# A hybrid encoder block on one core: wide forms first, turns ascending, sums' banks opened one product later, and the tail's waits split by halves

## The chip, the core and the metric

The kernel runs on one core of a Trainium2 chip. The metric is the device time of one execution in microseconds (us). Of each kernel several executions are timed; one more, profiled by the hardware, gives the trace from which all rows below come.

## What is computed

One layer (sequence 256, width 1024, float32) of an encoder: a norm, one input projection whose columns feed a differential attention and a Hyena convolution, an output projection with residual; then a router that picks 4 of 32 experts for each token, the experts, a residual, a gated embedding and a last norm. Cut to what matters here:

```python
top_logit, top_e = lax.top_k(logits, TOP_K)          # 4 of 32 for each of 256 tokens
top_w = jax.nn.softmax(top_logit, axis=-1)
def expert_block(args):
    e, idx = args
    xb = tok_pad[idx]
    g = jnp.minimum(xb @ w_gate[e] + b_gate[e], SWIGLU_LIMIT)
    u = jnp.clip(xb @ w_up[e] + b_up[e], -SWIGLU_LIMIT, SWIGLU_LIMIT)
    a = (u + 1.0) * (g * jax.nn.sigmoid(SWIGLU_ALPHA * g))
    return a @ w_down[e] + b_down[e]
...
h = h + moe_ffn(...)
e = rms_norm(p[i] @ w_ple[i], g_ple[i])
gate = jax.nn.sigmoid(h @ w_ple_gate[i] + b_ple_gate[i])
h = h + gate * e
return rms_norm(h, g_final)
```

## The kernel before

All five engines are programmed by hand, each with its own instruction stream and with semaphores between them. The order on each engine is the order of the code; there is no scheduler.

**The head.** TensorE (PE) runs the projections, attention, convolution and router. Meanwhile SyncE (SP) has put the weights of the first expert (six chunks of 2 MB: two each of gate, up and down) and the first three chunks of the second into a ring of nine places. The ring is then full until the first expert's chunks have been used.

**The experts.** Tokens are sorted into blocks of at most 64 by expert; here 31 experts get tokens, in 36 blocks. A loop over blocks (variable `b`, nested in laps of four) runs on PE, VectorE (DVE) and ScalarE (ACT). A block's gate and up products are made at the end of the iteration before it (block 0's ahead of the loop). One iteration of PE, for block b: if b is 1 or more, `scatter` adds the previous block's result into the four "sums' banks" (PSUM banks 0 to 3); two value loads from a table; transposes of the selection (L1049); the first part of `gather` of the next block's tokens (L948); transposes of the activations (L1057 or L1062); the rest of the gather; the down product of block b (`down` L1012, or `down_narrow` L1003); two value loads; `open_biases` (L968, or the narrow L984); and the gate and up products of block b+1 (`gate_up` L976, or `gate_up_narrow` L992).

A block of more than 32 tokens uses the *wide* form, a smaller one the *narrow* form. In addition an expert's weights stand in one of three rotations of the ring, the *turn* (0, 1, 2); the first expert has turn 0. So the down product and the gate and up product each stand six times in PE's code, three turns of either form, and branches hop over the five that aren't wanted. 25 blocks here are narrow and 11 wide; blocks 0 and 1 both belong to the first expert, are both wide and have turn 0.

The sums' banks are started by `open_sums` (L940): four matmuls that put the experts' down biases, weighted, into banks 0 to 3. Before the change these stand between the products of block 0 and the loop.

**SP's queue.** Each further chunk waits for `used` (a count of products that are done with a chunk, so that its place in the ring is free) and for the chunk before it at the same position to have landed. The first chunk that has to wait for a place, chunk 3 of the second expert, needs the seventh count of `used`: the first product (`gate_up(0, ...)`) of block 1. Ahead of it in SP's program stand two small loads, `bple` and `gple` (0.5 MB each), which wait for `opened`, the count of `open_sums`, because they overwrite the biases that `open_sums` reads.

**The tail.** Behind the loop PE scatters the last block (`scatter(s["scat"])`), DVE adds the banks onto `h`, PE transposes `h` (`turn_h2`, L1110), ACT and DVE each copy one half of the transposes to `hT`, and `final_gate` multiplies them by `w_ple_gate`, in five pieces (L1127). That weight is loaded in two halves, `wpg[0]` (used by k = 0 to 3) and `wpg[1]` (k = 4 to 7).

## Time and profile before

| | |
|---|---|
| time, median of 3 runs | 1151.17 us (1149.32 to 1152.02) |
| the profiled execution's own time | 1151.75 us |
| its span, first to last instruction | 1149.9 us |
| PE busy | 960.9 us (84% of the span) |
| DVE / ACT busy | 249.2 us / 257.0 us (22% each) |
| DMA moved | 420.64 MB, mean 366 GB/s |
| chain that ended last, by engine | DMA 50%, PE 42%, DVE 4%, issue 2%, ACT 2% |

The span is cut into what the profile calls busy and idle time of each engine. "issue" is time in which an engine waited for nothing that the profile shows. A matmul of float32 appears as two MATMUL rows (and two LDWEIGHTS rows, PEld) each; "x64" is 64 such rows. "PEclk" is the granted clock of TensorE as a share of 2.4 GHz.

### The profile page before, as it was taken

Reading aid. Unit: us, or ns where it says so; the run is one execution under the profiler, and the core shown is the slowest. Engines: PE = TensorE matmul, PEld = TensorE weight load, DVE = VectorE, ACT = ScalarE, POOL = GpSimd, SP = SyncE. Lnnn points to the kernel's source line nnn. Section 1 sums busy time; section 2 is a strip of 40 time slices with the busy share of each in tenths; the row PEclk is TensorE's granted clock in tenths of the full one; section 3 lists DMA queues with packets and bytes.
Section 4 is the critical chain, followed back from the end, with each engine's and each line's share of the span. In section 5 each row is a group of like instructions: output and inputs, shape, how many; then the busy total and the mean of one; then the engine's idle time right before and its main releaser. Section 6 shows DMA issues by size and latency. Waiting matters only on the chain.

```text
span 1149.9 us, 19125 instructions
## 1 busy us (share of the span) xinstructions
PE 960.9 (84%) x6700; PEld 425.3 (37%) x6701; DVE 249.2 (22%) x579; ACT 257.0 (22%) x397; POOL 30.7 (3%) x18
## 2 busy tenths in 40 slices
PE   7999999899996789999976666786667668999687
PEld 6667645334342233433322222232222223443234
DVE  2432765112121111211211111110101101111125
ACT  3113313113122111321221111121111111122115
POOL 0060102000000000000000000000000000000000
PEclk9999999999998899999988787898878879999889
DMA  9952235199999999999999999999999999999960
GB/s 330 384 227 74 96 146 220 40 400 430 429 428 429 429 429 429 429 429 427 427 429 429 428 429 429 429 429 429 429 429 429 429 429 429 428 428 429 428 251 37
DMA packets 35371, 420.64 MB, mean 366 GB/s; under 512 B 4951, under 2 KB 6264, under 8 KB 10648
## 3 DMA queue, kind: packets, MB, share of 16 engines
q1 hardware_dynamic: 35352, 420.37, 87.2%
q8 instruction: 14, 0.23, 0.1%
q14 instruction: 5, 0.04, 0.0%
HBM read 419.31 MB, written 1.05 MB: 366 GB/s over the span
## 4 chain that ended last, share of the span: by engine, by line
DMA 50%; PE 42%; DVE 4%; issue 2%; ACT 2%; SPq 0%; DVEq 0%; ACTq 0%
DMA ring<-in_w_up 49%; PE bank L976 8%; PE bank L660 6%; PE bank L1012 6%; PE bank L992 5%; PE bank L827 2%; PE bank L1003 2%; PE bank L948 2%; PE bank L958 1%; PE bank L649 1%; PE bank L1127 1%; PE bank L709 1%; PE bank L799 1%; PE bank L1062 1%; DMA cols<-in_cols 1%
## 5 line engine op out<-in xcount | busy, mean ns | idle before, releaser
L992 PE MATMUL bank<-ring,work 128*32 128x512 f32 x1600 | 237.7, 753 | 128.6 <-DMA ring<-in_w_up 127.3
L976 PE MATMUL bank<-ring,work 128*64 128x512 f32 x704 | 158.2, 600 | 15.3 <-DMA ring<-in_w_up 7.2
L992 PEld LDWEIGHTS bank<-ring,work 128*32 128x32 f32 x1600 | 65.2, 134 | 284.4 <-issue 284.0
L1482 DVE TENSOR_SCALAR work<-bank 64x512 f32<-64x512 f32 x25 | 17.1, 683 | 467.7 <-PE bank L992 467.7
L1003 PE MATMUL bank<-ring,work 128*32 128x512 f32 x800 | 91.0, 595 | 3.4 <-issue 3.0
L585 ACT ACTIVATE work<-work 64x512 f32<-64x512 f32 x25 | 15.8, 633 | 344.6 <-DVE work L1483 344.6
L976 PEld LDWEIGHTS bank<-ring,work 128*64 128x64 f32 x704 | 50.1, 138 | 115.3 <-issue 89.9
L1012 PE MATMUL bank<-ring,work 128*64 128x512 f32 x352 | 78.0, 595 | 7.7 <-issue 7.7
L958 PE MATMUL bank<-work 64*128 64x512 f32 x288 | 71.5, 615 | 1.9 <-issue 1.9
L660 PE MATMUL bank<-ring 128*128 128x256 f32 x320 | 72.4, 385 | 0.0
L948 PE MATMUL bank<-small,work 128*128 128x64 bf16 x1776 | 71.3, 198 | 0.8 <-DVE small L1375 0.8
L948 PEld LDWEIGHTS bank<-small,work 128*128 128x128 bf16 x1776 | 68.4, 117 | 3.3 <-DVE small L1375 1.6
L660 PEld LDWEIGHTS bank<-ring 128*128 128x128 f32 x320 | 60.9, 193 | 11.8 <-issue 3.8
L1467 DVE TENSOR_SCALAR work<-bank 128x512 f32<-128x512 f32 x11 | 7.6, 692 | 211.4 <-PE bank L976 211.2
L593 ACT COPY work<-bank 128x512 f32<-128x512 f32 x36 | 21.1, 586 | 136.8 <-PE bank L1012 69.9
L591 ACT ACT_TABLE_LOAD x36 | 46.2, 1283 | 0.6
L1012 PEld LDWEIGHTS bank<-ring,work 128*64 128x64 f32 x352 | 25.1, 137 | 52.0 <-issue 51.8
L958 PEld LDWEIGHTS bank<-work 64*128 64x128 f32 x288 | 24.8, 186 | 49.8 <-issue 49.8
L1003 PEld LDWEIGHTS bank<-ring,work 128*32 128x32 f32 x800 | 24.0, 109 | 49.8 <-issue 49.4
L578 ACT ACTIVATE work<-work 128x512 f32<-128x512 f32 x11 | 6.9, 630 | 154.2 <-DVE work L1467 154.2
L585 ACT ACT_TABLE_LOAD x25 | 32.1, 1283 | 20.2 <-issue 20.2
L1127 PE MATMUL bank<-ring,work 128*128 128x512 f32 (+1 forms) x80 | 29.6, 532 | 1.4 <-DVE work L1500 1.4
(273 smaller groups left out, 698.1 us busy)
## 6 DMA issues: line engine op xcount, KB each, us to landing
ring<-in_w_gate SPq DMA_DIRECT2D x62, 2048.0 KB, 28.8
ring<-in_w_up SPq DMA_DIRECT2D x62, 2048.0 KB, 29.2
ring<-in_w_down SPq DMA_DIRECT2D x62, 2048.0 KB, 29.2
ring<-in_w_in SPq DMA_DIRECT2D x5, 2048.0 KB, 18.7
ring<-in_w_out SPq DMA_DIRECT2D x1, 4096.0 KB, 16.8
ring<-in_w_ple_gate SPq DMA_DIRECT2D x2, 2048.0 KB, 33.8
ring<-in_w_in SPq DMA_DIRECT2D x2, 1024.0 KB, 9.2
h<-in_x SPq DMA_DIRECT2D x2, 512.0 KB, 3.8
```

What stands on the lines that cost most here:

```text
L585: sc.activation(sg[0:SLOTS], g[0:SLOTS], ACT.Sigmoid, scale=ALPHA).then_inc(s["sg"], 1)
L591: sc.copy(xg, ps[6][:]).then_inc(s["gxs"], 1)
L593: sc.copy(y, ps[7][:]).then_inc(s["ye"], CHUNKS)
L660: m = pe.matmul(half(6 + b, c), w, aT[:, k], start=k == 0, stop=k == KD - 1)
L827: m = pe.matmul(ps[(0, 2, 6, 7)[n]][:], mixT[:, k, P * (n // 2):P * (n // 2) + P], wout[:, k, 512 * (n % 2):512 * (n % 2) + 512], start=k ...
L948: m = pe.matmul(ps[6][:, SLOTS * k:SLOTS * k + SLOTS], tok3[n][:, i, 512 * (k // 4) + k % 4:512 * (k // 4) + 512:4], sel[:, i], start=i + ...
L958: m = pe.matmul(ps[2 * i + hh][:], selT[r, P * i:P * i + P], y[r, :], start=False, stop=False, skip_group_check=True)
L976: m = pe.matmul(ps[bk][64 * hh:64 * hh + 64, :], xg[:, SLOTS * k:SLOTS * k + SLOTS], w[:, j, 512 * hh:512 * hh + 512], start=False, stop=k ...
L992: m = pe.matmul(ps[4][NARROW * q:NARROW * q + NARROW, :], xg[:, SLOTS * k:SLOTS * k + NARROW], (wg, wu)[q // 2][:, j, 512 * (q % 2):512 * ...
L1003: m = pe.matmul(ps[7][NARROW * q:NARROW * q + NARROW, :], actT[:, at:at + NARROW], w[:, j, 512 * hh:512 * hh + 512], start=c == 4 and j < ...
L1012: m = pe.matmul(ps[7][64 * hh:64 * hh + 64, :], actT[:, at:at + SLOTS], w[:, j, 512 * hh:512 * hh + 512], start=c == 4 and j == 0, stop=c ...
L1127: m = pe.matmul(bank, hT[:, k, P * i:P * i + P], wpg[k // 4][:, k % 4, cs], start=k == 0, stop=k == KD - 1)
```

## The change

Five edits. (1) In the loop on PE, at both products, the wide form stands ahead of the narrow one, and within each form the turns stand 0, 1, 2 and no longer 2, 1, 0. (2) `open_sums` moves from ahead of the loop into the iteration of block 0, behind its down product. (3) SP waits for the table and loads its register ahead of the wait for `opened` and of the two small loads. (4) In the tail, PE transposes each half of `h` as soon as that half is added, each half of `w_ple_gate` has its own semaphore, and the waits of the first gate product stand inside the branch, ahead of k = 0 and of k = 4. (5) DVE copies the first row tile's transposes before it adds the second row tile.

```diff
--- before.py
+++ after.py
@@ -240,8 +240,9 @@
             "d_cols", "d_flt", "d_rope", "d_dft", "d_dec", "d_rw"))
         d_x = [sem(f"d_x{i}") for i in range(TI)]
         d_win = [sem(f"d_win{n}") for n in range(6)]
-        d_wout, d_ple, d_bdn, d_gains, d_tail, d_wpg = (sem(n) for n in (
-            "d_wout", "d_ple", "d_bdn", "d_gains", "d_tail", "d_wpg"))
+        d_wout, d_ple, d_bdn, d_gains, d_tail = (sem(n) for n in (
+            "d_wout", "d_ple", "d_bdn", "d_gains", "d_tail"))
+        d_wpg = [sem("d_wpg0"), sem("d_wpg1")]
         d_bias, d_win0b = sem("d_bias"), sem("d_win0b")
         d_w = [sem(f"d_w{c}") for c in range(CHUNKS)]
         names = ("V Y total a aTe aTs aTt aTv cnt conv dT dTs df dout en eraw ers essq estd ew ex f1 fa fd fdif "
@@ -328,13 +329,12 @@
             for c in range(3):
                 sp.wait_ge(d_w[c], 16)
                 load_first(1, c)
+
+            sp.wait_ge(s["tabr"], 4)
+            before = sp.value_load(table[0:1, TE:TE + 1], min_val=0, max_val=CHUNKS * NB)
             sp.wait_ge(s["opened"], 4)
             sp.dma_start(bple, a["b_ple_gate"][0:1, :].to_broadcast([P, D])).then_inc(d_tail, 16)
             sp.dma_start(gple, a["g_ple"][0:1, :].to_broadcast([P, D])).then_inc(d_gains, 16)
-
-
-            sp.wait_ge(s["tabr"], 4)
-            before = sp.value_load(table[0:1, TE:TE + 1], min_val=0, max_val=CHUNKS * NB)
             for c in range(3, CHUNKS):
                 sp.wait_ge(s["used"], before + (c - 2))
                 sp.wait_ge(d_w[c], 16)
@@ -362,7 +362,7 @@
                     for n in range(2):
                         sp.wait_ge(s["used"], earlier + (5 + n))
                         sp.dma_start(wpg[n], a["w_ple_gate"][0, 512 * n:512 * n + 512].rearrange("(j p) n -> p j n", p=P)
-                                     ).then_inc(d_wpg, 16)
+                                     ).then_inc(d_wpg[n], 16)
             sp.wait_ge(s["scat"], 1)
             sp.dma_start(gfin, a["g_final"].rearrange("(a n) -> a n", a=1).to_broadcast([P, D])).then_inc(d_tail, 16)
             for i in range(TI):
@@ -1029,8 +1029,6 @@
                 for step in between:
                     step()
             pe.wait_ge(s["tabr"], 4)
-            for n in range(4):
-                open_sums(n)
             blocks = pe.value_load(table[0:1, TE + NE - 1:TE + NE], min_val=0, max_val=CHUNKS * NB)
             with pe.Fori(0, NB, LAP) as lap:
                 with pe.If(lap * CHUNKS <= blocks):
@@ -1065,47 +1063,50 @@
                             gather(range(AHEAD, KD))
                             pe.wait_ge(s["sTs"], b + 1)
                             pe.wait_ge(s["aTe"], b + 1)
+                            with pe.If(form <= 2):
+                                for t in range(3):
+                                    with pe.If(form == t):
+                                        for c in range(4, CHUNKS):
+                                            pe.wait_ge(d_w[c], loaded + 16)
+                                            down(c, wslot[slot_of(t, c)])
+                                pe.wait_ge(s["gxs"], b + 1)
                             with pe.If(form >= 3):
-                                for t in (2, 1, 0):
+                                for t in range(3):
                                     with pe.If(form == t + 3):
                                         for c in range(4, CHUNKS):
                                             pe.wait_ge(d_w[c], loaded + 16)
                                             down_narrow(c, wslot[slot_of(t, c)])
                                 pe.wait_ge(s["gxs"], b + 1)
-                            with pe.If(form <= 2):
-                                for t in (2, 1, 0):
-                                    with pe.If(form == t):
-                                        for c in range(4, CHUNKS):
-                                            pe.wait_ge(d_w[c], loaded + 16)
-                                            down(c, wslot[slot_of(t, c)])
-                                pe.wait_ge(s["gxs"], b + 1)
+                            with pe.If(b <= 0):
+                                for n in range(4):
+                                    open_sums(n)
                             with pe.If(b * CHUNKS + 1 <= blocks):
                                 loaded_ = pe.value_load(table[0:1, bass.ds(b + (TB + 1), 1)], min_val=0, max_val=16 * NX)
                                 form_n = pe.value_load(table[0:1, bass.ds(b + (TR + 1), 1)], min_val=0, max_val=5)
                                 pe.wait_ge(s["gxs"], b + 2)
                                 pe.wait_ge(s["onehot"], b + 2)
+                                with pe.If(form_n <= 2):
+                                    open_biases()
+                                    for t in range(3):
+                                        with pe.If(form_n == t):
+                                            for c in range(4):
+                                                pe.wait_ge(d_w[c], loaded_ + 16)
+                                                gate_up(c, wslot[slot_of(t, c)])
+                                    pe.wait_ge(s["gxs"], b + 1)
                                 with pe.If(form_n >= 3):
                                     open_biases_narrow()
-                                    for t in (2, 1, 0):
+                                    for t in range(3):
                                         with pe.If(form_n == t + 3):
                                             for c in (0, 2):
                                                 pe.wait_ge(d_w[c], loaded_ + 16)
                                                 pe.wait_ge(d_w[c + 1], loaded_ + 16)
                                                 gate_up_narrow(c, wslot[slot_of(t, c)], wslot[slot_of(t, c + 1)])
                                     pe.wait_ge(s["gxs"], b + 1)
-                                with pe.If(form_n <= 2):
-                                    open_biases()
-                                    for t in (2, 1, 0):
-                                        with pe.If(form_n == t):
-                                            for c in range(4):
-                                                pe.wait_ge(d_w[c], loaded_ + 16)
-                                                gate_up(c, wslot[slot_of(t, c)])
-                                    pe.wait_ge(s["gxs"], b + 1)
                             pe.wait_ge(s["gxs"], b + 1)
 
             def turn_h2(i):
-                pe.wait_ge(s["h2"], 2 * i + 2)
                 for n in range(2):
+                    pe.wait_ge(s["h2"], 2 * i + n + 1)
                     for k in range(4):
                         m = pe.transpose(ps[4 + 2 * i + n][:, P * k:P * k + P],
                                          h[:, i, P * (4 * n + k):P * (4 * n + k) + P], ident)
@@ -1115,15 +1116,18 @@
             pe.wait_ge(s["ye"], blocks + CHUNKS)
             scatter(s["scat"])
             turn_h2(0)
-            pe.wait_ge(d_wpg, 32)
-            pe.wait_ge(s["h2Ts"], 1)
-            pe.wait_ge(s["h2Tv"], 1)
 
             def final_gate(n, wpg):
 
                 i, cs = PIECES[n]
                 bank = ps[n][:, 0:cs.stop - cs.start]
                 for k in range(KD):
+                    if n == 0 and k == 0:
+                        pe.wait_ge(d_wpg[0], 16)
+                        pe.wait_ge(s["h2Ts"], 1)
+                    if n == 0 and k == 4:
+                        pe.wait_ge(d_wpg[1], 16)
+                        pe.wait_ge(s["h2Tv"], 1)
                     m = pe.matmul(bank, hT[:, k, P * i:P * i + P], wpg[k // 4][:, k % 4, cs],
                                   start=k == 0, stop=k == KD - 1)
                 m.then_inc(s["gate"], 1)
@@ -1491,11 +1495,11 @@
                                               ALU.mult).then_inc(s["onehot"], 1)
 
 
-            for n in range(4):
-                dve.wait_ge(s["scat"], n // 2 + 1)
-                hp = h[:, n // 2, 512 * (n % 2):512 * (n % 2) + 512]
-                dve.tensor_tensor(hp, ps[n][:], hp, ALU.add).then_inc(s["h2"], 1)
-            for i in range(TI):
+            for i in range(TI):
+                dve.wait_ge(s["scat"], i + 1)
+                for n in range(2):
+                    hp = h[:, i, 512 * n:512 * n + 512]
+                    dve.tensor_tensor(hp, ps[2 * i + n][:], hp, ALU.add).then_inc(s["h2"], 1)
                 dve.wait_ge(s["h2T"], 2 * i + 2)
                 dve.tensor_copy(hT[:, 4:8, P * i:P * i + P], ps[5 + 2 * i][:].rearrange("p (k t) -> p k t", k=4)
                                 ).then_inc(s["h2Tv"], 1)
```

**Order, place 1: from block 0's last product ahead of the loop to its first transposes.** On PE, before; L976 is the last gate/up product of block 0, L940 `open_sums`, L1034 the load of the block count, L958 the scatter inside `if b >= 1`, L1049 the transposes of the selection:

```order
L976 MATMUL bank<-ring,work 64x512 x8
L940 MATMUL bank<-work,pwT 128x512 x4
L1034 TENSOR_LOAD table
L1034 ISA x2
L1035 UNCONDITIONAL_BRANCH
...
L958 MATMUL bank<-work 128x512 x4
...
L1049 MATMUL bank<-cols,work 128x128 x2
```

The same place in the changed kernel (line numbers two lower from here on):

```order
L976 MATMUL bank<-ring,work 64x512 x8
L1032 TENSOR_LOAD table
L1032 ISA x2
L1033 UNCONDITIONAL_BRANCH
...
L958 MATMUL bank<-work 128x512 x4
...
L1047 MATMUL bank<-cols,work 128x128 x2
```

The four matmuls of `open_sums` no longer stand between block 0's products and its transposes.

**Order, place 2: from the down product to the first wide gate/up product.** On PE, before, from the turn-0 wide down product (L1012) on; every L992 row is a narrow gate/up product of one turn, and every L976 row a wide one, in turns 2, 1, 0:

```order
L1012 MATMUL bank<-ring,work 64x512 x16
L1077 UNCONDITIONAL_BRANCH
L1075 UNCONDITIONAL_BRANCH
...
L984 MATMUL bank<-bias,rt 32x512 x4
...
L992 MATMUL bank<-ring,work 32x512 x32
...
L968 MATMUL bank<-bias,rt 64x512 x4
...
L976 MATMUL bank<-ring,work 64x512 x32
```

In the changed kernel, from the turn-0 wide down product on (L1003 is the narrow down product; the L976 row is turn 0, and the narrow gate/up forms come behind it):

```order
L1012 MATMUL bank<-ring,work 64x512 x16
L1068 UNCONDITIONAL_BRANCH
...
L1003 MATMUL bank<-ring,work 32x512 x16
...
L940 MATMUL bank<-work,pwT 128x512 x4
...
L968 MATMUL bank<-bias,rt 64x512 x4
L1091 COMPARE_AND_BRANCH
L1093 REGISTER_ALU
L976 MATMUL bank<-ring,work 64x512 x32
```

Between block 0's down product and block 1's gate/up product, PE's code before holds three narrow and two wide gate/up products that are hopped over (5 x 32 = 160 matmuls); now it holds two wide and three narrow down products (5 x 16 = 80 matmuls), and `open_sums`, which is run. The 160 matmuls now stand behind block 1's gate/up product, up to the end of the loop's body.

**Order, place 3: the tail.** On PE, before, from the last scatter on, with the semaphores that each row waits for:

```order
L958 MATMUL bank<-work 128x512 [waits s_ye]
L958 MATMUL bank<-work 128x512 x3
L1110 MATMUL bank<-cols,h 128x128 [waits s_h2]
L1110 MATMUL bank<-cols,h 128x128 x7
L1132 COMPARE_AND_BRANCH [waits s_h2Tv,s_h2Ts,d_wpg]
L1127 MATMUL bank<-ring,work 128x512 x8
```

And in the changed kernel, from the second half of the first transposes on:

```order
L1111 MATMUL bank<-cols,h 128x128 [waits s_h2]
L1111 MATMUL bank<-cols,h 128x128 x3
L1136 COMPARE_AND_BRANCH
L1131 MATMUL bank<-ring,work 128x512 [waits s_h2Ts,d_wpg0]
L1131 MATMUL bank<-ring,work 128x512 x3
L1131 MATMUL bank<-ring,work 128x512 [waits s_h2Tv,d_wpg1]
L1131 MATMUL bank<-ring,work 128x512 x3
```

The branch no longer waits, the first four matmuls of the gate wait for ACT's copy and the first half of the weight alone, and the other four for DVE's copy and the second half.

## Rows read from the trace of the kernel before

**Rows 1.** The page: the span, DMA in 40 slices, the instruction queue (packets, MB, share).

```profile
span 1149.9 us, 19125 instructions
...
DMA  9952235199999999999999999999999999999960
...
q8 instruction: 14, 0.23, 0.1%
```

**Rows 2.** The chain that ended last, 206 to 240 us: start, us, what.

```profile
206.48 3.63 PE bank L940 x8
210.10 0.37 PE bank L1049 x2
...
213.71 7.09 PE bank L1012 x32
...
221.23 3.18 issue
224.41 15.65 PE bank L976 x64
```

**Rows 3.** SP's own issues in order of time: start, us, queue.

```profile
210.50 0.43 SPq L333 DMA_DIRECT2D work<-in_g_ple  x1
229.80 0.33 SPq L312 DMA_DIRECT2D ring<-in_w_up  x1
...
249.64 0.34 SPq L354 DMA_DIRECT2D ring<-in_w_up  x1
```

**Rows 4.** DMA from 219 to 232 us, in 40 slices.

```profile
GB/s 0 0 0 0 0 0 0 50 0 0 0 0 0 0 0 0 0 50 0 0 0 0 0 0 0 0 0 0 50 0 0 0 0 0 0 0 454 202 151 252
...
q8 instruction: 3, 0.05, 1.4%
```

**Rows 5.** DMA from 240 to 1110 us, every queue that moved anything: packets, MB, share.

```profile
q1 hardware_dynamic: 26390, 372.05, 100.6%
q14 instruction: 1, 0.01, 0.0%
```

**Rows 6.** Windows: us, busy (x rows) PE, PEld, DVE, ACT, POOL, PEclk, DMA share, GB/s.

```profile
224.40:228.30 3.90, 3.88 (x10) 1.23 (x12) 0.00 (x0) 0.00 (x0) 0.00 (x0) 0.56 0.03 8
...
1109.00:1110.50 1.50, 1.09 (x8) 0.86 (x8) 1.50 (x4) 0.50 (x1) 0.00 (x0) 1.00 0.87 284
...
1111.80:1113.50 1.70, 1.70 (x3) 0.94 (x4) 0.00 (x0) 0.00 (x0) 0.00 (x0) 0.65 0.04 10
1113.50:1115.50 2.00, 2.00 (x3) 0.69 (x3) 0.00 (x0) 0.00 (x0) 0.00 (x0) 0.50 0.00 0
```

**Rows 7.** DVE, last step of a wide block's activation, blocks 0 and 1.

```profile
208.57 0.69 DVE L1473 TENSOR_TENSOR work<-work 128x512 f32<-128x512 f32 x1
...
242.16 0.69 DVE L1473 TENSOR_TENSOR work<-work 128x512 f32<-128x512 f32 x1
```

**Rows 8.** PE's idle time before a wide down product of turn 0, of turn 2.

```profile
245.95 7.09 PE L1012 MATMUL bank<-ring,work 128*64 128x512 f32 x32 [0.93 <-issue]
...
452.59 7.09 PE L1012 MATMUL bank<-ring,work 128*64 128x512 f32 x32 [0.40 <-issue]
```

**Rows 9.** The tail in order of time.

```profile
1105.04 0.59 ACT L593 COPY work<-bank 128x512 f32<-128x512 f32 x1 [2.89 <-PE bank L1003]
1106.79 1.99 PE L958 MATMUL bank<-work 64*128 64x512 f32 x8 [1.87 <-issue]
...
1107.96 2.48 DVE L1497 TENSOR_TENSOR h<-bank,h 128x512 f32<-128x512 f32 x4 [8.81 <-PE bank L958]
1109.31 1.09 PE L1110 MATMUL bank<-cols,h 128*128 128x128 f32 x8 [0.53 <-DVE h L1497]
1110.00 0.59 ACT L598 COPY work<-bank 128x512 f32<-128x512 f32 x1 [4.38 <-PE bank L1110]
...
1111.80 8.82 PE L1127 MATMUL bank<-ring,work 128*128 128x512 f32 x16 [1.40 <-DVE work L1500]
1120.45 1.04 PE L1110 MATMUL bank<-cols,h 128*128 128x128 f32 x8
```

## The prediction

> **What bounds the kernel now.** I read first the page's slices, then the chain of waits in order of time, then SP's own issues, then windows of the two ends. The slices show DMA at nine tenths or more from the ninth slice to the last but two [rows 1], and from 240 to 1110 us the data queue is busy 100.6% of the time, with 372.05 MB moved in 870 us, 428 GB/s [rows 5]. So a chunk of 2 MB (2.097 million bytes) takes 4.9 us, and the weights run as one stream without a hole. The reader is to see two things in this. Work that PE does in the loop costs nothing as long as SP's loads are issued before the stream runs dry. And the time is the sum of three parts: when the stream starts, its length, which no edit touches (the same bytes), and what comes behind its last chunk. The change can act at the two ends alone.
>
> The stream starts with SP's issue at 229.80 [rows 3]; its data flow from slice 37 of 40, 219 + 36 x 0.325 = 230.7 us [rows 4]. That issue waits for the first product of block 1, which PE begins at 224.41. Ahead of it the chain is PE's alone: `open_sums` 3.63 us, transposes and gather, the down product at 213.71 for 7.09 us, an idle 3.18 us, then the product [rows 2].
>
> **The head, part by part.**
>
> *`open_sums` out of the way of block 0.* In block 1 the activation's last step ends at 242.16 + 0.69 = 242.85 [rows 7] and the down product starts at 245.95 [rows 8], 3.10 later. In block 0 that step ends at 208.57 + 0.69 = 209.26 [rows 7], long hidden behind `open_sums` (to 210.10) and what follows it. Without it the down product can start at 209.26 + 3.10 = 212.36. The scatter is no obstacle, as block 0 has none. Of the 3.10, 0.93 is idle time of a turn-0 wide form, which stands behind all hops; turn 2, two hops sooner, idles 0.40 [rows 8]. The new order puts turn 0 of the wide form behind no hop, so its idle is 0.40 at most and 0 at least: the start is between 211.4 and 211.8, or 212.4 if the hops don't matter. I take 211.8, 1.9 us earlier than 213.71.
>
> *Behind the down product.* It ends at 218.9. Now `open_sums` stands here: 3.63, then 0.43 for the biases (220.80 to 221.23, as the down product ends 7.09 after 213.71), so the product of block 1 starts at 222.95 if nothing else idles. Before, 3.18 us were idle here, though all inputs were there. Rows 4 show what happened: the instruction queue, idle as a rule, moved single packets at about 221.4, in that gap, and at 224.7, right behind it, and between 240 and 1110 it moved none [rows 5]; in the whole run it moved 14, 0.23 MB, so some 16 KB each [rows 1]. I read this as code that PE had not yet held: the hop over 160 matmuls of forms not wanted ran into code that had to be brought, once. Now only 80 matmuls are hopped over, and `open_sums` and a product of 7.09 us give cover for it. I price the gap at 0; its other bound is 3.18 again.
>
> *The clock.* Behind that gap PE ran 3.90 us at a granted clock of 0.56 [rows 6], between its two levels of 1.2 and 2.4 GHz, which lost 3.90 x 0.44 = 1.7 us. It had been idle for 3.18 us before. Without the gap I count no loss. So the first piece of the product takes 229.80 - 224.41 - 1.7 = 3.7 us, and SP issues at 222.95 + 3.7 = 226.65: 3.1 us earlier than 229.80.
>
> *SP's queue.* The loads `bple` and `gple` now wait until 222.5 for `opened`, and the weights' first load stands behind them. Their 1 MB is worth 2.5 us at 428 GB/s and has 4.2 us until 226.65; before, they were issued by 210.93 [rows 3]. I charge 0.2 us for overlap, bounds 0 and 2.5. The table's load ahead of that wait costs nothing: SP is waiting anyway.
>
> *Where the stall goes next.* The fifth load of the stream was issued at 249.64 [rows 3], when the four before it had 230.7 + 4 x 4.9 = 250.3 to run; with the 0.9 from issue to flow the stream was about 0.3 us short. This load waits for the first half of block 1's down product. That product moves by 3.1 (start and clock) and by the shorter hop, at least 0.5, so by 3.6, and has 0.5 more room than the stream's shift. But the 160 matmuls not wanted now stand behind block 1's product, so their code is brought there. PE has a product of 14 us in hand while this happens, against 7 before; I take 0.5 us of stall, bounds 0 and 3.2. The room takes it. Later blocks hop within code that PE holds: the wide ones gain about 0.5, the narrow ones lose about as much, and all that is under the stream.
>
> Head: -3.1 + 0.2 = **-2.9 us**.
>
> **The tail.** The last scatter begins at 1106.79 and its rows end at 1108.78; DVE's four adds take 2.48, so 0.62 each, the first done at 1107.96 + 0.62 = 1108.58. PE transposed from 1109.31 because it waited for two adds; now it starts at 1108.8. ACT's copy began 0.69 behind the transposes' start and takes 0.59 [rows 9]: hT's first half is there at 1110.1, and the gate starts at about 1110.2 instead of 1111.80, -1.6 us. DVE's copy of the other half ends at 1110.8, ahead of k = 4, which comes 3.4 us after k = 0. `w_ple_gate` had landed by 1111.80 and moves ahead with the stream. The last exit from the loop, 1106.79 - 1105.04 - 0.59 = 1.16 us of idle behind ACT's copy, I leave as it is: one hop less, one compare more.
>
> The clock again: it is 1.00 from 1109.0 to 1110.5 and 0.65 and 0.50 from 1111.8 to 1115.5, behind 1.40 us of idle time [rows 6, 9]. That costs 1.7 x 0.35 + 2.0 x 0.5 = 1.6 us. A gate that starts at 1110.2, with 0.3 us of idle before it, starts on the high level and I take it to stay there: another -1.6, bounds 0 and -1.6. All that follows hangs on the second transposes at 1120.45, so it moves with them, DVE's new order (copy ahead of the second adds) included: those adds are wanted 7 us later.
>
> Tail: **-3.2 us**. Sum: -6.1. Against the profiled execution's own 1151.75 this gives 1145.65; the median of the runs is 0.6 below that execution, and I say **1145.4 us**.
>
> **Rivals.** A measurement of this kernel tells about 0.2%, 2.3 us, from no change.
>
> *The gate starts cold all the same.* For it speaks that PE is mostly idle from 1105 to 1110. Then the tail gives 1.6: 1151.5 - 2.9 - 1.6 = 1147.0.
>
> *The code's price moves with the code.* The gap of 3.18 and its slow clock stay, but nothing worse: the head gives nothing, the tail 3.2: about 1148.3. Against it: 80 matmuls are hopped over, not 160.
>
> The Trainium skill's page "Runtime: NRT & Kernel Launch", section "Instruction fetch mechanics", has a stronger form of this: a taken branch to code outside a window of two pages of 16 KiB must fetch it before going on. By that, PE would pay at hops in every pass of the loop, whichever order the forms have, and only the tail would gain: 1148.3 too. The trace disagrees: no packet on PE's side in 870 us [rows 5], and hops of 0.40 to 0.93 us [rows 8].
>
> *Nothing arrives.* Another chain sets the end, or the head's gain is lost to the fifth load's wait and the gate starts late: 1150.
>
> *Slower: the fetch is paid twice, behind `open_sums`.* If the gap stays in front of block 1's product, that starts at 218.9 + 3.63 + 0.43 + 3.18 = 226.1 on the low clock, and SP issues at 226.1 + 5.4 = 231.5, 1.7 late. If the 160 matmuls then stall PE by another 3.2 ahead of block 1's down product, the fifth load is late by 2.9 more. Head +4.6, tail -1.6: 1154.5. It decides once both stalls together pass some 5 us. Against it speaks that the second has 14 us of cover.
>
> **Chances and range.** My forecast 0.52 (own range 1143.6 to 1147.0); cold gate 0.16; the price of the code moves 0.13, of which 0.02 by the page's rule; nothing arrives 0.10; slower 0.09. Faster by over 0.2% means under 1148.9: the first two and most of the third, 0.78. Within: 0.13. Slower: 0.09. The range runs from 1143.3 (the bounds at their good ends, 1144.5, less 1.2 of the 1.85 by which the lowest run lies under the median) to 1149.6 and leaves out the slower case and part of "nothing arrives".
>
> **What would show it.** `open_sums` behind the down product, that at about 211.8; idle time ahead of block 1's first product under 1 us and clock 1.00 there; SP's first ring load at about 226.7; no hole in DMA near 250; the last gate's start 1.6 ahead of its old distance to the scatter, with clock 1.00. Wrong would be: a gap of 3 us moved behind the down product or behind block 1's product; a hole in the stream; a gate that starts below full clock.

## The result, and the profile after

| | before | changed |
|---|---|---|
| median, timed side by side (10 runs each) | 1151.33 us (1149.32 to 1152.24) | 1154.28 us (1150.67 to 1155.44) |
| ratio to before, 95% interval | | 1.0027 [1.0019, 1.0036] |
| profiled execution: its own time, span | 1151.75 us, 1149.9 us | 1152.66 us, 1150.9 us |

The change made the kernel about 3 us slower; the forecast was 1145.4 us and faster. A second set of 12 runs of the changed kernel gave 1.0026 [1.0014, 1.0038].

The page of the changed kernel, with the lines that answer to [rows 1]:

```profile
span 1150.9 us, 19161 instructions
...
DMA  9961335189999999999999999999999999999970
GB/s 321 370 249 74 108 135 220 49 352 430 429 428 429 430 428 429 428 428 427 428 428 428 429 429 428 428 429 428 428 428 428 428 428 428 427 428 428 429 283 37
...
q8 instruction: 14, 0.23, 0.1%
```

The picture is that of before: one stream from the ninth slice on, and again 14 packets of code. The difference sits in a few microseconds. The chain of waits of the changed kernel, which answers to [rows 2] (start, us, what; left out are steps of the gather and of the activation):

```profile
188.37 0.55 PE bank L968 x4
...
207.42 0.70 DVE work L1477
...
208.58 1.12 PE bank L1060 x4
...
211.31 7.44 PE bank L1012 x32
218.75 3.63 PE bank L940 x8
222.37 0.97 PE bank L968 x4
223.34 15.01 PE bank L976 x64
238.35 4.21 issue
242.57 3.54 PE bank L958 x8
```

Three things are to be seen. The idle 3.18 us ahead of block 1's product (L976) are gone. `open_sums` (L940) now stands in the chain with its full 3.63 us. And behind block 1's product there is a new idle time, 4.21 us, which this view calls "issue", and behind it a scatter (L958) of 3.54 us; at full clock the same scatter takes 1.92 (gate_turns, below).

SP's issues, which answer to [rows 3]:

```profile
222.78 0.43 SPq L337 DMA_DIRECT2D work<-in_g_ple  x1
228.10 0.33 SPq L313 DMA_DIRECT2D ring<-in_w_up  x1
...
252.53 0.34 SPq L354 DMA_DIRECT2D ring<-in_w_up  x1
```

The first load is issued 1.7 us earlier than before (229.80), but the fifth 2.9 us later (249.64): 24.4 us behind the first instead of 19.8. The four chunks in flight are worth 4 x 4.9 = 19.6 us, so the stream cannot bridge that. DMA from 245 to 260 us in 40 slices, of the changed kernel and then of the kernel before:

```profile
DMA  6999969979954122100000991767989997989969
...
DMA packets 307, 4.44 MB, mean 296 GB/s; under 512 B 36, under 2 KB 36, under 8 KB 36
```

```profile
DMA  9996998969969999992999998959999889797998
...
DMA packets 429, 6.24 MB, mean 416 GB/s; under 512 B 48, under 2 KB 48, under 8 KB 48
```

Here 1.80 MB are missing, 4.2 us at 428 GB/s. From 262 to 1110 us the stream is full again (363.01 MB, queue 100.6% busy), so nothing gives them back.

TensorE's clock in both places (columns as in [rows 6]):

```profile
205.40:208.50 3.10, 1.03 (x20) 0.92 (x20) 2.80 (x5) 0.89 (x2) 0.00 (x0) 1.00 0.02 5
208.50:211.30 2.80, 2.72 (x36) 2.58 (x38) 0.00 (x0) 1.54 (x2) 0.00 (x0) 0.54 0.00 0
...
222.40:226.00 3.60, 3.60 (x12) 1.18 (x14) 0.00 (x0) 0.00 (x0) 0.00 (x0) 0.53 0.70 196
...
238.30:242.50 4.20, 0.05 (x2) 0.00 (x0) 2.83 (x5) 0.63 (x1) 0.00 (x0) 1.00 1.01 415
242.50:246.00 3.50, 3.43 (x8) 1.03 (x8) 0.00 (x0) 0.00 (x0) 0.00 (x0) 0.55 0.97 412
```

PE works 1.03 of the 3.10 us before 208.5, since it now waits for the activation with nothing to do, and then runs near 1.2 GHz; near 1.2 GHz again behind `open_sums`; and again behind the 4.21 us of idle time. Only of the last place do the other runs show that the idle time goes with the low clock (see the point on the head's gain).

**Where the idle time comes from.** The branches of PE's sequencer have rows of their own in the trace. The lines below give the line, how often it ran, its shortest, median and longest time in ns, and its first and last start in us. They are those of the kernel before, opened_only, the changed kernel, order_only and hop_128; the experiments are described below:

```profile
L1099 PEldq COMPARE_BRANCH  x30: 63/206/3222, 220.6 to 1014.0; - x30
L1099 PEldq COMPARE_BRANCH  x30: 66/206/3202, 219.6 to 1014.6; - x30
L1096 PEldq COMPARE_BRANCH  x60: 76/169/6612, 234.8 to 1095.7; - x60
L1095 PEldq COMPARE_BRANCH  x60: 67/169/7182, 231.7 to 1093.6; - x60
L1104 PEldq COMPARE_BRANCH  x51: 76/169/5377, 231.5 to 1091.7; - x51
```

The longest is in each the first to run. In the changed kernel it is the hop over the narrow gate and up forms (L1096): it begins at 234.83, when 3.52 us of block 1's product are still to run, and takes 6.61 us. Some 1.1 us of further branches and register loads follow. So 6.61 - 3.52 + 1.13 = 4.22 us are left over, which is the idle time seen. Between the row's start and its end the two packets of code move.

The tail in order of time, which answers to [rows 9]:

```profile
1107.15 0.58 ACT L593 COPY work<-bank 128x512 f32<-128x512 f32 x1 [2.64 <-PE bank L1003]
...
1109.44 3.43 PE L958 MATMUL bank<-work 64*128 64x512 f32 x8 [2.41 <-issue]
...
1112.81 1.29 PE L1111 MATMUL bank<-cols,h 128*128 128x128 f32 x8
...
1113.69 0.59 ACT L598 COPY work<-bank 128x512 f32<-128x512 f32 x1 [5.96 <-PE bank L1111]
...
1114.42 7.11 PE L1131 MATMUL bank<-ring,work 128*128 128x512 f32 x16 [0.33 <-ACT work L598]
```

The gate is warm (7.11 us instead of 8.82) and is released by ACT's copy alone, as forecast. But the scatter ahead of it takes 3.43 instead of 1.99, so it starts 4.98 us behind the scatter's start, as before (5.01).

**One ruler for all runs.** The part before block 0's first product varies by 2 us from execution to execution, without the change touching it (that product's biases start at 189.45 before, at 188.30 in the changed kernel and at 190.40 in dead_code). So the table counts from that row, in us, in the profiled executions; the names are those of the experiments below. "Up to gate" runs from PE's start on the last `w_up` chunk to the end of the first gate piece.

| kernel | first load | fifth behind first | last w_up chunk | up to gate | span |
|---|---|---|---|---|---|
| before | 40.35 | 19.84 | 900.24 | 30.93 | 1149.9 |
| changed | 39.80 | 24.43 | 905.16 | 28.07 | 1150.9 |
| changed, again | 39.73 | 24.67 | 905.00 | 28.08 | 1152.4 |
| order_only | 35.71 | 25.64 | 902.13 | 29.29 | 1150.0 |
| opened_only | 37.85 | 19.84 | 900.31 | 31.04 | 1150.4 |
| tail_only | 38.70 | 19.84 | 899.27 | 27.27 | 1146.0 |
| gate_turns | 35.98 | 19.87 | 897.67 | 29.07 | 1145.0 |
| narrow_gate_first | 39.86 | 19.08 | 902.28 | 28.09 | 1148.6 |
| dead_code | 39.76 | 24.79 | 905.49 | 27.89 | 1153.1 |
| order_tail | 35.42 | 25.73 | 901.22 | 26.73 | 1147.1 |
| hop_128 | 35.90 | 25.03 | 901.11 | 29.84 | 1149.2 |
| down_mixed | 37.22 | 19.04 | 898.24 | 26.50 | 1143.4 |
| tail_turns | 35.93 | 19.86 | 896.22 | 27.46 | 1141.8 |
| tail_turns, again | 36.41 | 19.85 | 897.20 | 27.73 | 1144.2 |

The fifth load shows which kernels have the hole near 250 us: it comes 19 to 20 us behind the first where the stream has none, over 24 where it has. The table isn't exact to a microsecond: tail_only has the head of the kernel before, and its first load still comes 1.65 us earlier, as the kernel before was profiled with the low clock there [rows 6] and tail_only was not (its product took 13.95 us instead of 15.65). And it doesn't give the whole time: narrow_gate_first has no hole near 250, yet its last chunk is 2.0 us later than before. Some 2 us of that are smaller holes later on (62.64 MB from 434 to 581 us against 62.92 before, 63.77 from 900 to 1050 against 64.33); why PE falls behind there stays open.

### The profile page after: what moved, and what is told of

It reads as the page before. It is cut to its first block, busy times and chain, and to the rows that moved or that the text cites. A ratio compares the mean times of both kernels' runs of the same rounds, so it can differ in the third digit from the quotient of the medians.

```text
span 1150.9 us, 19161 instructions
## 1 busy us (share of the span) xinstructions
PE 966.0 (84%) x6700; PEld 439.7 (38%) x6701; DVE 249.1 (22%) x579; ACT 256.7 (22%) x397; POOL 30.7 (3%) x18
## 4 chain that ended last, share of the span: by engine, by line
DMA 49%; PE 42%; DVE 4%; issue 2%; ACT 2%; SPq 0%; DVEq 0%; ACTq 0%
DMA ring<-in_w_up 47%; PE bank L976 9%; PE bank L992 6%; PE bank L1012 6%; PE bank L660 6%; PE bank L1003 3%; PE bank L827 2%; PE bank L948 2%; PE bank L958 2%; PE bank L649 1%; DMA ring<-in_w_down 1%; PE bank L709 1%; PE bank L799 1%; PE bank L1131 1%; DMA cols<-in_cols 1%
## 5 line engine op out<-in xcount | busy, mean ns | idle before, releaser
L992 PE MATMUL bank<-ring,work 128*32 128x512 f32 x1600 | 239.7, 758 | 118.4 <-DMA ring<-in_w_up 116.6
L992 PEld LDWEIGHTS bank<-ring,work 128*32 128x32 f32 x1600 | 65.7, 135 | 276.3 <-issue 275.8
L976 PE MATMUL bank<-ring,work 128*64 128x512 f32 x704 | 158.0, 599 | 12.2 <-DMA ring<-in_w_up 7.1
L1003 PE MATMUL bank<-ring,work 128*32 128x512 f32 x800 | 91.0, 595 | 8.7 <-issue 7.9
L976 PEld LDWEIGHTS bank<-ring,work 128*64 128x64 f32 x704 | 57.7, 138 | 104.4 <-issue 69.9
L1012 PE MATMUL bank<-ring,work 128*64 128x512 f32 x352 | 79.0, 597 | 4.0 <-issue 3.6
L958 PE MATMUL bank<-work 64*128 64x512 f32 x288 | 74.5, 638 | 6.6 <-issue 6.6
L1012 PEld LDWEIGHTS bank<-ring,work 128*64 128x64 f32 x352 | 30.9, 138 | 43.5 <-issue 36.6
L958 PEld LDWEIGHTS bank<-work 64*128 64x128 f32 x288 | 25.5, 190 | 54.8 <-issue 54.8
L1003 PEld LDWEIGHTS bank<-ring,work 128*32 128x32 f32 x800 | 24.3, 109 | 55.4 <-issue 55.4
L827 PE MATMUL bank<-ring 128*128 128x512 f32 x64 | 28.4, 595 | 0.0
```

Source lines behind the costliest of these rows:

```text
L827: m = pe.matmul(ps[(0, 2, 6, 7)[n]][:], mixT[:, k, P * (n // 2):P * (n // 2) + P], wout[:, k, 512 * (n % 2):512 * (n % 2) + 512], start=k ...
L958: m = pe.matmul(ps[2 * i + hh][:], selT[r, P * i:P * i + P], y[r, :], start=False, stop=False, skip_group_check=True)
L976: m = pe.matmul(ps[bk][64 * hh:64 * hh + 64, :], xg[:, SLOTS * k:SLOTS * k + SLOTS], w[:, j, 512 * hh:512 * hh + 512], start=False, stop=k ...
L992: m = pe.matmul(ps[4][NARROW * q:NARROW * q + NARROW, :], xg[:, SLOTS * k:SLOTS * k + NARROW], (wg, wu)[q // 2][:, j, 512 * (q % 2):512 * ...
L1003: m = pe.matmul(ps[7][NARROW * q:NARROW * q + NARROW, :], actT[:, at:at + NARROW], w[:, j, 512 * hh:512 * hh + 512], start=c == 4 and j < ...
L1012: m = pe.matmul(ps[7][64 * hh:64 * hh + 64, :], actT[:, at:at + SLOTS], w[:, j, 512 * hh:512 * hh + 512], start=c == 4 and j == 0, stop=c ...
```

## The experiments

Ratios are to the kernel before, timed on the same chip, with 95% intervals. First the parts, one at a time.

**The order alone (edit 1).** Both products get the order of the changed kernel; `open_sums` stays ahead of the loop. Shown is the down product, cut; the wide form's old place, further down, goes, and the gate and up products change alike.

```diff
+                            with pe.If(form <= 2):
+                                for t in range(3):
...
                             with pe.If(form >= 3):
-                                for t in (2, 1, 0):
+                                for t in range(3):
...
```

> The kernel before with edit 1 alone (forms and turns at both products). Theory A, code brought once per hop: the 3.18 us of idle time ahead of block 1's product is gone and SP's first ring load comes some 4 to 5 us earlier, but 4 us of idle time stand behind that product, the fifth load of the stream comes when it did before (about 249) and the time is that of before within 1 us. Theory B, the new order costs at every pass (25 narrow blocks of 36 hop further): no idle time of 4 us in one place, slower by 2 us or more.

Measured: 1.0017 [1.0006, 1.0027]. Its chain of waits:

```profile
206.31 3.63 PE bank L940 x8
...
212.58 7.09 PE bank L1012 x32
219.67 1.23 issue
220.90 0.62 PE bank L968 x4
221.52 13.73 PE bank L976 x64
235.25 4.80 issue
240.06 3.79 PE bank L958 x8
```

The order takes the 3.18 us away (1.23 are left) and brings the first load forward by 4.64 us, some 1.7 of it by the full clock (13.73 us for the product instead of 15.65); and it brings 4.80 us of idle time behind block 1's product. So both the gain and the loss at the head belong to edit 1.

**The move of `open_sums` alone (edits 2 and 3).**

```diff
-            for n in range(4):
-                open_sums(n)
...
+                            with pe.If(b <= 0):
+                                for n in range(4):
+                                    open_sums(n)
...
```

> The kernel before with edits 2 and 3 alone (open_sums behind block 0's down product, SP's waits). Theory A: the hop over 160 matmuls stays ahead of block 1's product, but open_sums' 3.6 us now cover it; that product starts about 1 us earlier and at full clock, SP's first ring load at about 227, no idle time of over 1 us behind that product, time 2 to 3 us under before. Theory C, the damage comes from SP's queue (two loads of 0.5 MB right ahead of the stream): the first ring load or the stream behind it is late, time 1 us or more over before.

Measured: 1.0007 [0.9995, 1.0018], not the 2 to 3 us under before that I expected. The head went as expected: no idle time behind the down product, none behind block 1's; the first load comes 2.50 us earlier. The stalled branch is there all the same, and as long as before (3.20 us against 3.22, L1099 above). But it begins at 219.64, with 4.4 us still to run, nearly all `open_sums` and biases, and those cover it whole; in the kernel before 0.6 us were left to run, and 3.18 showed. Yet the last chunk lands where it did (900.31 against 900.24). Of the 2.50 us, 0.8 are a hole between 434 and 581 us, where PE paces the stream (busy 18.0 to 19.9 of every 20 us from 430 to 570 in the kernel before); 62.59 MB moved there against 62.92; where the rest goes isn't settled.

**The tail alone (edits 4 and 5).**

```diff
-                pe.wait_ge(s["h2"], 2 * i + 2)
                 for n in range(2):
+                    pe.wait_ge(s["h2"], 2 * i + n + 1)
...
```

> The kernel before with edits 4 and 5 alone (the tail). Head as before. Theory A: from the last scatter's start to the gate's start 3.4 us and no longer 5.0, if the clock is high through it, and the first gate piece in 7 us and no longer 8.8: time 1.6 to 3.2 us under before. If the gain of the tail was only luck of the clock in one execution: within 1 us of before.

Measured: 0.9975 [0.9964, 0.9986]. In its timeline the scatter is warm and the gate starts 3.34 us behind it:

```profile
1106.22 1.99 PE L959 MATMUL bank<-work 64*128 64x512 f32 x8 [1.82 <-issue]
...
1109.56 7.11 PE L1131 MATMUL bank<-ring,work 128*128 128x512 f32 x16 [0.17 <-ACT work L599]
```

**The changed kernel again**, with its idle time in a second execution.

> The changed kernel once more beside the others on one chip. Theory A: 2 to 4 us over before, with an idle stretch of about 4 us behind block 1's product, the scatter behind it at half clock, and a hole of some 4 us in the DMA stream near 250. If that stretch was an accident of one execution: not there this time.

Measured: 1.0026 [1.0014, 1.0038]; 4.37 us idle behind block 1's product, then a scatter of 3.68.

**Only the turns of the gate and up products.** The kernel before, with turn 0 first in both forms, but the narrow forms still ahead. Now 96 matmuls are hopped over ahead of block 1's product and 64 behind it.

```diff
-                                    for t in (2, 1, 0):
+                                    for t in range(3):
```

> The kernel before with one part of edit 1: at the gate/up product the turns stand 0, 1, 2 within each form, and the narrow form stays first. So 96 matmuls are hopped over ahead of block 1's product (before: 160) and 64 behind it (before: 0). Theory A, the idle time grows with the code hopped over for the first time, and two short hops fit under the products: no idle time over 1 us at either place, SP's first ring load 4 to 5 us earlier than before, the fifth too, no hole near 250. If the stream keeps that, 3 to 4.5 us under before; if the blocks from 447 to 570 us, where TensorE is the limit, swallow part of it, 1 to 3 us under before. Theory B, ascending turns cost at every pass: slower than before.

Measured: 0.9961 [0.9948, 0.9974]. Chain of waits:

```profile
213.88 7.09 PE bank L1012 x32
220.97 0.43 PE bank L968 x4
221.40 13.73 PE bank L976 x64
235.14 1.92 PE bank L958 x8
```

Both idle times are gone, all of these rows run at full clock, and the stream has no hole.

**The same with the tail's edits.**

> The kernel of gate_turns with the tail's edits 4 and 5 as well. If the two gains add: 4 to 7 us under before, and under the kernel with the tail's edits alone. If the head's gain is swallowed on the way: as the kernel with the tail's edits alone, 2.7 us under before.

Measured: 0.9942 [0.9926, 0.9957], 1143.96 us. It beats both kernels.

**The changed kernel with its narrow gate and up forms ahead of the wide ones.** All five edits stay; only the blocks `form_n >= 3` and `form_n <= 2` change places.

```diff
-                                with pe.If(form_n <= 2):
-                                    open_biases()
...
                                 with pe.If(form_n >= 3):
...
+                                with pe.If(form_n <= 2):
+                                    open_biases()
...
```

> The changed kernel with one thing back: at the gate/up product the narrow form stands first again (turns stay ascending). 96 matmuls ahead of block 1's product, under open_sums; 64 behind it and no longer 160. Theory A: the idle 4.2 us behind block 1's product are gone and with them the hole near 250; SP's first ring load as in the changed kernel or up to 2 us earlier; 4 to 6 us under the changed kernel. Theory B, the order costs at every pass: within 1 us of the changed kernel.

Measured: 0.9990 [0.9980, 1.0001], some 4 us better than the changed kernel, by the two ratios. No idle time, the scatter at 1.92 us directly behind block 1's product, the fifth load 19.08 behind the first. This is the most direct evidence of what the 160 matmuls hopped over behind block 1's product cost: the fifth load comes 5.35 us earlier behind the first. By the last chunk 2.9 of it arrive.

**More code to hop over.** The changed kernel with 64 more matmuls at the end of the loop's body, in a branch that no block takes, so that no work is left out or added.

```diff
+                                with pe.If(form_n >= 6):
+                                    for c in (0, 2, 0, 2):
+                                        gate_up_narrow(c, wslot[0], wslot[1])
```

> The changed kernel with 64 more matmuls behind the last gate/up form of the loop's body, inside a branch that is never taken (form 6 or more; forms go to 5). The work done is the same. Theory A: the first hop behind block 1's product now passes 224 matmuls and needs one packet of instructions more, so its idle time is 7 to 8 us and no longer 4.2, the hole in the stream is 3 us wider, and the time 2.5 to 4 us over the changed kernel. If the loop's code then no longer fits in what TensorE holds, instruction packets move in every pass and the time is tens of us over. If the idle time has another cause than code: no difference from the changed kernel.

Measured: 1.0018 [1.0009, 1.0028], no slower than the changed kernel. The chain:

```profile
240.42 4.50 issue
244.92 3.64 PE bank L958 x8
```

I had expected some 3 us more; that was wrong. With 224 matmuls hopped over instead of 160 the idle time is 4.50 against 4.21 and 4.37, and the first branch behind block 1's product lasts 6.97 us against 6.61 and 6.84. In each, two packets of code move during that branch, and six from 204 to 262 us. So the idle time doesn't grow with the code hopped over from 160 on.

**A dose between.** gate_turns with one narrow turn ahead of the wide forms and two behind them: 32 matmuls hopped over ahead, 128 behind.

```diff
-                                    for t in range(3):
+                                    for t in (0,):
...
+                                    for t in (1, 2):
```

> The faster gate and up order with one narrow turn ahead of the wide forms and two behind them: 32 matmuls are hopped over ahead of block 1's product, 128 behind it (96 and 64 in gate_turns, none and 160 in the changed kernel). If a hop costs only when its target is code that isn't yet at hand, and that code ends somewhere within the 160, the answer is all or nothing: 4 to 5 us of idle time behind block 1's product, its scatter at half clock and a hole in the stream near 250 us, ratio about 1.000; or none of the three and 0.996. If it grows with the matmuls that are hopped over, the idle time is some 3 us and the ratio between them. I take all: idle 4.4.

Measured: 0.9993 [0.9983, 1.0002]. Chain, and DMA from 233 to 238 us:

```profile
221.34 13.73 PE bank L976 x64
235.07 2.90 issue
237.97 3.78 PE bank L958 x8
```

```profile
DMA packets 147, 2.15 MB, mean 429 GB/s; under 512 B 16, under 2 KB 16, under 8 KB 16
...
q8 instruction: 1, 0.02, 1.2%
```

The idle time is neither 4.4 nor none, but 2.90: my "all or nothing" missed. One packet moves while the branch waits here, two in the changed kernel (from 237 to 240 us: `q8 instruction: 2, 0.03, 5.2%`). The branch takes 5.38 us instead of 6.61, from the same 3.5 us ahead of the product's end. So behind block 1's product the idle time goes by packets: 2.90 with one, 4.21, 4.37, 4.50, 4.56 and 4.80 with two. Ahead of that product it has no fixed size: with one packet it is 3.18 in the kernel before, 2.04 in tail_only, which has the same head, and none in opened_only. There the work still queued decides. For the total, 2.90 with the cold scatter is already enough: the fifth load is 25.03 behind the first, and the stream has its hole. The price of the hole is what decides, not the idle time itself.

**Order and tail together, `open_sums` left where it was.**

> Edits 1, 4 and 5 together, open_sums left ahead of the loop. My account: the head is that of the order alone (no idle 3.2 us ahead of block 1's first product, 4.2 to 4.8 us of idle time behind it, the last chunk's landing at 902 from the first bias row), and the tail that of the changed kernel (scatter to gate 4.98, gate piece 7.11). That gives 1.1 us less than the order alone, about 1151.3 us against 1150.5 to 1151.4 before (ratio 0.999 to 1.001), and some 3 us less than the changed kernel: the move of open_sums, a gain by itself of nothing, costs the changed kernel 3. The rival, that the effects don't depend on one another, adds up the three parts: 1.0017 for the order, 0.9975 for the tail, 0.999.

Measured: 0.9993 [0.9984, 1.0003], 1149.10 us. That fits my account and the simple sum of the parts alike (0.999), so it doesn't tell these two apart. Against the changed kernel's 1.0027 it shows that the move of `open_sums`, worth nothing by itself, costs 3 to 4 us once the order is changed (last chunk at 905.16 against 901.22). The rows show why the two don't add up: in the old order the moved 3.63 us cover a stall, in the new one little is left there to cover (0.97 us of idle time in order_tail).

**tail_turns with a mixed down product**: wide turns 0, 1, 2 ahead of narrow turns 2, 1, 0. Against tail_turns, cut:

```diff
-                            with pe.If(form >= 3):
-                                for t in (2, 1, 0):
+                            with pe.If(form <= 2):
+                                for t in range(3):
...
-                            with pe.If(form <= 2):
+                            with pe.If(form >= 3):
...
```

> tail_turns with the down product's wide forms ahead of its narrow ones, wide turns ascending, narrow turns descending; the gate and up products as in tail_turns. The down products of blocks 0 and 1 start about 0.5 us earlier, the exit from the loop behind the last narrow down product keeps its one short hop. Between block 0's down product and block 1's product stand 80 more matmuls (80 + 96), behind block 1's still 64. If the hop there stays within code at hand or is brought behind the 7 us product, 0 to 1 us under tail_turns, ratio 0.9935 to 0.994. If the longer hop ahead of block 1's product falls beyond it, the 3.2 us gap and its half clock come back, ratio 0.998.

Measured: 0.9966 [0.9955, 0.9978]. The second of the two outcomes named, in part: 176 matmuls now lie between the two products, and the chain has `219.71 2.71 issue` between them. The half clock named with it did not come (the product took 13.73 us). The first load is 0.8 to 1.3 us later than in tail_turns.

**tail_turns again**, beside these.

> The same kernel as tail_turns, for its interval beside the others of this call: 0.994, from 0.9926 to 0.9957; no idle time of 3 us or more ahead of or behind block 1's product, first load 36 us behind the first bias row, the fifth 19.9 behind it, gate 3.3 us behind the scatter.

Measured: 0.9951 [0.9938, 0.9964], 1144.67 us. Its gate started 4.34 us behind the scatter, not 3.3: the clock was low over the scatter's end and the transposes (2.53 and 1.97 us, against 1.99 and 1.25). With the first interval the version stands at 0.994 to 0.995.

## Why the prediction was wrong, point by point

**The step that failed: "Where the stall goes next".** It saw that the 160 matmuls would now be hopped over behind block 1's product and that their code had to be brought there. It priced that at 0.5 us, bounds 0 and 3.2, because "PE has a product of 14 us in hand while this happens", and said "The room takes it". The stall was 4.21 us, over the upper bound, and the room was 0.5. Two terms of the step were wrong, the cover and the length of the stall.

*The cover.* PE had not 14 us in hand when the branch began but 3.5. The sequencer hands the product's matmuls over and meets the branch only when it has done so: in all six executions with a stall behind block 1's product the branch begins 3.5 us ahead of the product's end. What counts is this lead, not the length of the product. In the kernel before the same holds: the lead at the down product's end (the first branch behind it begins at 216.75, the product ends at 220.80) had gone into register loads and other branches, one of them 1.40 us long, and only 0.6 us were left when the branch of 3.22 us began. Work behind that point does cover a stall, as opened_only shows.

*The length.* The branch took 6.61 us where the prediction's bound was the 3.2 of the old idle time. Ahead of block 1's product, with the DMA queues all but idle, the packet began 0.5 to 0.9 us behind the branch's start (before, opened_only, tail_only). Behind that product, with the stream running, it began 2.5 to 3.1 us behind it. So the same kind of branch with one packet takes 2.84 to 3.22 us at the first place and 5.38 at the second (hop_128), and with two packets 6.61 to 7.18. That the packet of code waits behind the weights is my reading; no run varied the stream alone.

Two costs then followed that the step didn't have: the scatter at the low clock (3.54 against 1.92, +1.6), and the hole, because the fifth load came 4.6 us later behind the first. The hole turned a late load into 4.2 us of lost stream. On the ruler the last chunk is 4.92 later: -0.55 from the first load, +4.59 from the fifth, and 0.9 that the runs don't settle.

The Trainium skill's page "Runtime: NRT & Kernel Launch", section "Instruction fetch mechanics", says that a taken branch to code outside a window of two pages has to fetch it before going on, and that prefetch runs straight ahead. The long branches with packets in them agree for the first pass. For later passes the traces disagree: from 262 to 1110 us neither the changed kernel nor dead_code moves a packet of code, and the median of the same branch is 0.17 us, though all turns are jumped to.

**The head's gain was too large: -3.1 forecast for the first load, -0.55 measured on the ruler.** The miss of 2.6 has four pieces, each the changed kernel's row against the working. The down product starts at 23.0 us on the ruler (211.31 - 188.30) where 211.8 - 189.45 = 22.35 was forecast; it takes 7.44 instead of 7.09; the biases 0.97 instead of 0.43; and the first piece of the product 228.10 - 223.34 = 4.76 instead of 3.7. That is 0.66 + 0.35 + 0.54 + 1.06 = 2.6. All four lie at or behind the two stretches of low clock. "Without the gap I count no loss" failed, but what brought the low clock is open. It isn't the empty wait for block 0's activation: opened_only has the same wait and keeps the full clock there and behind `open_sums` (1.00 from 223.5 to 227.1), while gate_turns has `open_sums` in that wait and falls to the low level all the same. Three windows, columns as in [rows 6], the first two of opened_only and the third of gate_turns:

```profile
206.70:209.90 3.20, 1.03 (x22) 0.92 (x20) 2.83 (x5) 0.89 (x2) 0.00 (x0) 1.00 0.02 5
209.90:212.80 2.90, 1.75 (x36) 1.65 (x36) 0.90 (x4) 2.03 (x3) 0.00 (x0) 1.00 0.02 6
209.70:213.20 3.50, 3.50 (x54) 3.44 (x52) 0.00 (x0) 1.73 (x3) 0.00 (x0) 0.51 0.74 199
```

Apart from the clock, `open_sums` ahead of the loop filled PE's wait for block 0's activation. Taken out, PE waits, and the same 3.63 us stand later in the chain in full. The order alone brought 4.64 us at the first load; with `open_sums` moved as well, 0.55. Both figures are against one execution of the kernel before that had lost 1.7 us to the clock ahead of that load.

**The gap ahead of block 1's product goes away with the order: right.** 0 us in the changed kernel, 1.23 in order_only, 0 in gate_turns. The changed kernel still has a branch of 2.71 us there, from 215.24 on, but the down product runs until 218.75 and covers it, as the prediction had it.

**The loop pays for its code once: right.** From 262 to 1110 us the changed kernel moves no packet of code on that queue.

**`bple` and `gple`: no delay seen.** They are issued at 222.41 and 222.78, ahead of 228.10, and don't hold up the first load. Their share in what opened_only lost isn't settled.

**The tail: the mechanism right, the sum in the changed kernel near by luck.** -3.2 forecast, 28.07 - 30.93 = -2.86 measured, -3.66 in tail_only. The two mechanisms came as described: release by ACT's copy, and a warm gate, 7.11. In tail_only both gave what was forecast (the gate starts 3.34 us behind the scatter instead of 5.01). In the changed kernel the warm gate gave 1.7 us and the earlier start nothing (4.98 instead of 5.01), as the scatter ahead of it was cold. And "one hop less, one compare more" at the last exit, counted as 0, became 0.55: 1109.44 - 1107.73 = 1.71 us behind ACT's copy against 1.16, most likely since turn 0 now stands first and the exit of the last block has more hops. In exchange PE's last `w_up` piece fell on a better stretch of the clock (4.96 us against 6.37), which is chance: it takes 3.70 to 6.47 us in the profiled executions. Without this 1.4 the tail's gain would have been 1.45. Whether the cold scatter follows from the longer exit isn't settled: it was 2.9 to 3.5 us in order_only, order_tail, narrow_gate_first and the changed kernel, but 1.99 in dead_code with the same exit (2.37 idle), and 2.42 in gate_turns with the short one.

**The rivals.** Nearest was the slower one, 1154.5 us: its second half, the 160 matmuls that stall PE ahead of block 1's down product, is what happened. Its first half, the gap that stays in front of block 1's product, did not, and it took the gate as cold, which it wasn't; so that its 1154.5 lies beside the measured 1154.28 is luck. It got 0.09, and "Against it speaks that the second has 14 us of cover" is the sentence that kept it there.

**The sum.** Forecast: stream -2.9, tail -3.2. Measured between the profiled executions on the ruler: last chunk +4.92, up to gate -2.86, behind it +0.1, together +2.15; the spans differ by only 1.0, because the part ahead of the ruler was 1.15 shorter by chance. By medians it is +2.95.

## What to carry to other kernels

In a loop whose body holds many variants behind branches, the first passes bring the code: put the variants that the first blocks use so that no hop passes over more than is at hand, and look where each stall lands on a queue with no slack. Don't call a stall covered because the engine has long work ahead of it. Look up in the trace when the sequencer reaches the branch, and count as cover only what the engine still has to run from there on (3.5 us here, of a product of 14 us). Don't carry the length of a stall from an idle stretch of the DMA queues to a busy one. And work that fills an engine's wait for another is free; moved behind, it is paid in full, unless it covers a stall there.

## What the runs showed of the hardware

- The first time a branch leads to code that isn't at hand, the branch itself lasts 2.45 to 7.2 us; the median of the same branches is 0.17 to 0.21. The row ends 1.4 to 1.6 us behind the end of the last packet of code moved in it (16 KB each, 0.23 MB in 14), in all 16 such rows of over 2 us. With idle DMA queues one packet made 2.45 to 3.22 us; with the stream running one made 5.38 and two 6.61 to 7.18.
- Of such a branch behind block 1's product 3.5 us were covered in all six executions, and some 1.1 us of further branches and register loads came on top. In matmuls hopped over there the idle time was: 64, none; 128, 2.90; 160, 4.21 to 4.80; 224, 4.50. Each matmul here is four rows of the trace, two weight loads and two multiplies. By the 64 bytes of an instruction that the Trainium skill's page "Perfetto Trace Analysis", section "The 4-stage abstract model", gives, an estimate is 16 KB for 64 of them, 32 KB for 128 and 40 KB for 160.
- Code that is hopped over and never jumped into isn't brought: dead_code moved no more packets than the changed kernel, six each from 204 to 262 us and 14 in all. All code of the loop stayed at hand for the other passes.
- The exit from the loop took 0.87 us (down_mixed) to 1.71 us (changed) behind ACT's copy, by the order of the forms and turns.
- Behind the idle time after block 1's product the granted clock stood at or near 1.2 GHz: 0.50 behind 2.90 us in hop_128, 0.55 behind 4.21 in the changed kernel. There the scatter took 3.5 to 3.8 us instead of 1.92. An idle time doesn't always bring the low clock: behind 2.71 us in down_mixed the product ran at 1.00.
